# Late modulation vectors: per-feature columns by narrow matmuls instead of a masked row reduction

**Profile.** One profiled execution on the slowest core, in us unless ns is written; L12 is line 12 of the kernel. 1 busy time (PEld: TensorE's weight loads), 2 busy tenths in 40 slices (PEclk: granted clock), 3 DMA queues, 4 the chain that ended last, 5 costly groups with the idle time before them and its releaser, 6 DMA issues. The chain is left out here.

```text
span 3044.1 us, 28610 instructions
## 1 busy us (share of the span) xinstructions
PE 2742.9 (90%) x10136; PEld 1542.9 (51%) x10136; DVE 1463.3 (48%) x3094; ACT 541.1 (18%) x1215; POOL 723.0 (24%) x620
## 2 busy tenths in 40 slices
PE   6999999999998599959889987999899889888888
PEld 3445534456445333324435666888788733333333
DVE  1134301213012322232037379889798776777773
ACT  2033300011001011131136310111133500000004
POOL 0000000000000121210000026655486165555540
PEclk9999999999998799979999998999999999999998
DMA  5101251620123599951300229999999399999982
GB/s 212 55 28 57 88 230 63 241 80 34 56 111 129 236 420 394 384 194 63 118 14 1 92 90 326 411 402 400 408 371 381 120 383 413 414 413 412 413 360 117
DMA packets 142576, 695.23 MB, mean 228 GB/s; under 512 B 20466, under 2 KB 21874, under 8 KB 110578
## 3 DMA queue, kind: packets, MB, share of 16 engines
q1 hardware_dynamic: 59858, 409.35, 34.0%
q0 software_dynamic: 81792, 281.07, 23.7%
q10 hardware_dynamic: 800, 3.15, 0.3%
HBM read 702.93 MB, written 48.23 MB: 247 GB/s over the span
## 5 line engine op out<-in xcount | busy, mean ns | idle before, releaser
L512 PE MATMUL ps<-hT,pm_coef_table 128*128 128x256 f32 (+1 forms) x2432 | 509.3, 372 | 30.5 <-DVE hT L438 24.4
L2532 PE MATMUL ps<-hT 128*128 128x512 f32 x1024 | 461.8, 604 | 65.8 <-DVE hT L2813 43.0
L2381 POOL DMA_INDIRECT wring<-in_peer_u,pm_rows x256 | 348.0, 1359 | 678.0 <-DVEq L2759 459.6
L512 PEld LDWEIGHTS ps<-hT,pm_coef_table 128*128 128x128 f32 x2432 | 446.2, 193 | 87.7 <-issue 31.3
L512 PE MATMUL ps<-hT,wring 128*128 128x512 f32 (+2 forms) x976 | 412.2, 583 | 10.5 <-PEq L677 2.9
L2819 DVE SCALAR_TENSOR_TENSOR h_tok<-wring,pm_coef,h_tok 128x1024 f32<-128x1024 f32 x256 | 325.4, 1282 | 121.9 <-DMA wring<-in_peer_v,pm_rows 118.7
L2381 POOL DMA_INDIRECT wring<-in_peer_v,pm_rows x256 | 309.1, 1207 | 277.5 <-DVE h_tok L2819 231.2
L2532 PEld LDWEIGHTS ps<-hT 128*128 128x128 f32 x1024 | 189.8, 191 | 337.1 <-issue 238.4
L2641 DVE CUSTOM_DVE_ANT_0 wring<-wring,pm_coef_table 128x1024 f32<-128x1024 f32 x256 | 303.9, 1221 | 39.2 <-DMA wring<-in_peer_u,pm_rows 32.9
L512 PEld LDWEIGHTS ps<-hT,wring 128*128 128x128 f32 (+1 forms) x976 | 185.1, 191 | 231.7 <-issue 229.8
L1578 POOL COPY ex_idx<-row_token 128x1 uint32 (+1 forms) x24 | 4.4, 185 | 1146.3 <-PEq L1710 1014.9
(11 more groups left out here) (431 smaller groups left out, 2744.9 us busy)
## 6 DMA issues: line engine op xcount, KB each, us to landing
ex_gu<-in_experts SPq DMA_DIRECT2D x32, 2048.0 KB
pm_coef_table<-in_peer_uT SPq DMA_DIRECT2D x64, 1024.0 KB
hT<-in_peer_v SPq DMA_DIRECT2D x64, 1024.0 KB
ex_dn<-in_experts SPq DMA_DIRECT2D x48, 1024.0 KB
wring<-in_w_in SPq DMA_DIRECT2D x21, 2048.0 KB, 8.1
wring<-in_experts SPq DMA_DIRECT2D x16, 2048.0 KB
ada_w<-in_w_ada SPq DMA_DIRECT2D x12, 2048.0 KB
g_dram_out<-pm_coef_table SPq DMA_DIRECT2D x64, 256.0 KB
```

The lines of the kernel that those rows point to most:

```text
L512: mm = env.nc.tensor.matmul(out, w[:, k, lo:hi], rhs(k), start=(k == 0), stop=(k == KD - 1))
L2381: nc.gpsimd.indirect_dma_start(ring[n % RING], None, dram[name], bass.IndirectOffsetOnAxis(ap=rows[:, t, j:j + 1], axis=0)).then_inc(got[n ...
L2532: mm = nc.tensor.matmul(env.ps[:, OUT[k], :], W[n % 2][:, at:at + P], vr[p % 2][:, m % 2 * D + k % 2 * WBLK:m % 2 * D + (k % 2 + 1) * WBLK ...
```

**Timings so far.**

| what | value |
|---|---|
| device time, median of 3 runs | 3046.42 us (3045.88 to 3051.13) |
| time of the profiled execution | 3045.88 us |
| its span | 3044.1 us |
| TensorE (PE) busy | 2742.9 us, 90% |
| TensorE weight load (PEld) busy | 1542.9 us, 51% |
| VectorE (DVE) busy | 1463.3 us, 48% |
| ScalarE (ACT) busy | 541.1 us, 18% |
| GpSimd (POOL) busy | 723.0 us, 24% |
| mean TensorE clock granted, share of full speed | 0.958 |

**Reference program.**

```python
sh1, sc1, g1, sh2, sc2, g2 = jnp.split(
    (jax.nn.silu(c) @ w_ada[layer] + b_ada[layer])[:, None, :], 6, axis=-1)
...
hl = modulate(rmsnorm(h_lat, norm_mix[layer]), sh1, sc1)        # h * (1 + scale) + shift
l_gla, l_ret, l_mg, l_mr, _ = mixer_heads(hl, *mix_args, ctx_states, (rows, cols))
h_lat = h_lat + g1 * merge_branches(l_gla, l_ret, l_mg, l_mr, *merge_args)
h_lat = h_lat + g2 * hier_moe(modulate(rmsnorm(h_lat, norm_ffn[layer]), sh2, sc2), *moe_args)
```

**Patch.** The row that goes over to the columns is now used as the stationary operand of 32 matmuls with a two-column moving operand (`env.sel[:, P:P+2]`). Each gives the 128 features of one piece as a PSUM column for each of two vectors, all into one bank; VectorE adds the biases in one operation. Only the four gate blocks are still spread over all partitions; to each of those products a second matmul adds the bias, with a row of ones as its stationary operand and one partition of `brow` as its moving one, and VectorE copies the sum to the gates. The bias of the gates is loaded to one partition instead of 128. The identity products and reductions are gone. All eight row blocks are waited for ahead of the first of these matmuls. The stage takes 5 PSUM tiles for this instead of 8, so later products fall on other banks.

```diff
--- before.py
+++ after.py
@@ -262,19 +262,16 @@
         self.env, nc = env, env.nc
         self.w = st.enter_context(nc.sbuf_tensor(name + "_w", [P, 3, KD * WBLK], F32))
         self.row = st.enter_context(nc.sbuf_tensor(name + "_row", [P, ADA_LATER * WBLK], F32))
-        self.brow = st.enter_context(nc.sbuf_tensor(name + "_brow", [P, 2, D], F32))
-        self.diag = st.enter_context(nc.sbuf_tensor(name + "_diag", [P, 2, WBLK], F32))
+        self.brow = st.enter_context(nc.sbuf_tensor(name + "_brow", [1, 2 * D], F32))
         self.w_in, self.w0 = zip(*(env.again(f"table_in{n}", 32) for n in range(4)))
         self.b_in, self.b0 = env.again("proj_in", 16)
         self.cols_done, self.cols0 = env.again("ada_cols_done", 1)
-        self.diag_set, self.col_set = env.sem(name + "_diag_set"), env.sem(name + "_col_set")
         self.tiles = []
 
     def load(self, sp, first, last):
         env, nc = self.env, self.env.nc
         if first == 0:
-            nc.sync.dma_start(self.brow[:].rearrange("p g d -> p (g d)"),
-                              env.dram["b_gates"].broadcast_to([P, 2 * D])).then_inc(self.b_in, 16)
+            nc.sync.dma_start(self.brow[:], env.dram["b_gates"]).then_inc(self.b_in, 16)
         for n in range(first, last):
             if n >= 3:
                 product_done(env, sp, self.tiles[n - 3])
@@ -289,40 +286,37 @@
         product_done(env, v, t)
         env.nc.vector.tensor_copy(self.row[:, n * WBLK:(n + 1) * WBLK], env.ps[:, t[0], :]).then_inc(env.bank_free[t[0]], 1)
 
-    def columns_on_tensor(self, pe, t_bc):
+    def columns_on_tensor(self, pe, t_col, t_bc):
         env, nc = self.env, self.env.nc
-        for n, t in enumerate(t_bc):
-            evacuated(env, pe, self.tiles[n])
+        for t in self.tiles:
+            evacuated(env, pe, t)
+        bank_ready(env, pe, t_col)
+        for j in range(32):
+            mm = nc.tensor.matmul(env.ps[:, t_col[0], 2 * j:2 * j + 2], self.row[:, j * P:(j + 1) * P],
+                                  env.sel[:, P:P + 2], start=True, stop=True)
+        mm.then_inc(env.bank_full[t_col[0]], 1)
+        pe.wait_ge(self.b_in, self.b0 + 16)
+        for i, t in enumerate(t_bc):
             bank_ready(env, pe, t)
-            nc.tensor.matmul(env.ps[:, t[0], :], env.sel[:, 0:P], self.row[:, n * WBLK:(n + 1) * WBLK],
-                             start=True, stop=True).then_inc(env.bank_full[t[0]], 1)
-
-    def columns_on_vector(self, v, t_bc):
+            at = (0 if i < 2 else 3) * D + (i % 2) * WBLK
+            nc.tensor.matmul(env.ps[:, t[0], :], env.sel[:, 0:P], self.row[:, at:at + WBLK], start=True, stop=False)
+            nc.tensor.matmul(env.ps[:, t[0], :], env.ones[0:1, :], self.brow[0:1, i * WBLK:(i + 1) * WBLK],
+                             start=False, stop=True).then_inc(env.bank_full[t[0]], 1)
+
+    def columns_on_vector(self, v, t_col, t_bc):
         env, nc = self.env, self.env.nc
-        v.wait_ge(self.b_in, self.b0 + 16)
-        v.wait_ge(env.const_in, 48)
-        wide = [P, 4, P]
-        for n, t in enumerate(t_bc):
-            product_done(env, v, t)
-            if n // 2 in (0, 3):
-                gate, cs = n // 6, slice(n % 2 * WBLK, (n % 2 + 1) * WBLK)
-                nc.vector.tensor_tensor(env.gates[:, gate, cs], env.ps[:, t[0], :], self.brow[:, gate, cs],
-                                        ALU.add).then_inc(env.bank_free[t[0]], 1)
-                continue
-            i = n - 2
-            if i >= 2:
-                v.wait_ge(self.col_set, i - 1)
-            spread = self.diag[:, i % 2, :].rearrange("p (j q) -> p j q", q=P)
-            nc.vector.tensor_tensor(spread, env.ps[:, t[0], :].rearrange("p (j q) -> p j q", q=P),
-                                    env.ident[:].unsqueeze(1).broadcast_to(wide), ALU.mult).then_inc(env.bank_free[t[0]], 1)
-            evacuated(env, v, t)
-            nc.vector.reduce_sum(env.ada[:, 24 + 4 * i:28 + 4 * i, 0], spread, axis=AX.X).then_inc(self.col_set, 1)
-        v.wait_ge(self.col_set, 4)
-        nc.vector.tensor_tensor(env.ada[:, 24:40, 0], env.ada[:, 24:40, 0], col(env, "b_ada", 24, 16),
-                                ALU.add).then_inc(self.diag_set, 1)
-        v.wait_ge(self.diag_set, 1)
+        product_done(env, v, t_col)
+        nc.vector.tensor_tensor(
+            env.ada[:, 16:48, :], env.ps[:, t_col[0], 0:64].rearrange("p (j c) -> p j c", c=2),
+            col(env, "b_ada", 16, 32).unsqueeze(2).broadcast_to([P, 32, 2]), ALU.add).then_inc(
+            env.bank_free[t_col[0]], 1)
+        evacuated(env, v, t_col)
         nc.vector.scalar_tensor_tensor(env.gain[:, 2, :], env.ada[:, 32:40, 0], 1.0,
                                        col(env, "norm_ffn", 0, 8), ALU.add, ALU.mult).then_inc(self.cols_done, 1)
+        for i, t in enumerate(t_bc):
+            product_done(env, v, t)
+            nc.vector.tensor_copy(env.gates[:, i // 2, (i % 2) * WBLK:(i % 2 + 1) * WBLK],
+                                  env.ps[:, t[0], :]).then_inc(env.bank_free[t[0]], 1)
         v.wait_ge(self.cols_done, self.cols0 + 1)
 
 
@@ -905,7 +899,7 @@
         y_t.append(env.tile())
         if late and j + 8 - LATE0 < ADA_LATER:
             late.tiles.append(env.tile())
-    t_bc = env.tiles(ADA_LATER) if late else None
+    t_col, t_bc = (env.tile(), env.tiles(4)) if late else (None, None)
     y_t += env.tiles(4)
     b_y = [env.take_block(y_t[3]), env.take_block(y_t[7])]
     y_s, _ = env.again("br_merged", 0 if first else KD)
@@ -936,7 +930,7 @@
                         late.block_on_vector(v, n)
                 for j, t in enumerate(y_t):
                     if late and j == 4:
-                        late.columns_on_vector(v, t_bc)
+                        late.columns_on_vector(v, t_col, t_bc)
                     product_done(env, v, t)
                     evacuated(env, v, m_t[j])
                     out = yT[:, j, :] if first else merge[:, j, :]
@@ -959,7 +953,7 @@
                             late.block_on_tensor(pe, 4 * i + j - LATE0)
                 for i, b in enumerate(b_y):
                     if late and i == 1:
-                        late.columns_on_tensor(pe, t_bc)
+                        late.columns_on_tensor(pe, t_col, t_bc)
                     w = block_view(env, pe, b)
                     for j in range(4):
                         t = y_t[4 * i + j]
```

**After the run.** New time over old: 1.0063, so slower.

The changed kernel took 3067.44 us (median; 3066.08 to 3071.15), against 3047.41 us for the kernel before beside it: 20.0 us more. The ratio is 1.0063, interval [1.0051, 1.0075]. The span of its profiled execution was 3064.3 us, 20.2 us longer. Slower was the forecast, but the time lies outside the range given, 3053 to 3061.5 us, and the added time is 20.0 us where about 11 us were forecast.

The account below looks back on a forecast made before the run. TensorE's own sequence was taken to bound the gla branch stage: 10.3 us for narrow matmuls, 0 for wide ones, 1 to 2 us of low clock, about +11.5 us in sum; 3057.5 us predicted, range 3053 to 3061.5.

Parts of the forecast that it names:

- TensorE sets the pace of this stage, and the saved VectorE work is worth nothing: Gla branch stage: VectorE waits 4.36 us for TensorE, so removing its identity products, reductions and bias sums gives nothing back.
- The smaller bias load is worth nothing: Gla branch stage: no TensorE wait ended with a transfer, so loading less bias gives nothing back.
- 32 narrow matmuls, partly at half clock, take 10.3 us: Added on TensorE in the gla branch stage: 64 records, half at 1.2 GHz, about 3.9 + 6.4 = 10.3 us.
- The 16 wide records take 7.0 us as before, plus 1 to 2 us of low clock: Four spreading and four bias products: 16 records, difference 0; another 1 to 2 us if they start at low clock.
- Everything behind shifts whole: Stages behind the gla branch stage: a chain starting when it ends, so they shift by its whole added time, about +11.5 us.

**Why the prediction had the right sign and half the size.**

The main cause of the measured 20.0 us is work added on TensorE's own path, during which its granted clock falls to half. The change adds two kinds of matmul there: narrow ones with two moving columns, which make the columns, and bias products that contract over one partition, which add the gate bias. The narrow ones bring the clock down, and while the one-partition products take turns with full-height ones (over 128 partitions) it does not come back. In the changed kernel the granted clock was 0.50, 1.2 GHz, from about 475.2 to 502.5 us, while TensorE was busy without a pause. With the narrow matmuls alone, the stretch from the first changed matmul to the next projection, and that projection, took 10.3 us more than before, with the one-partition bias products alone 6.7 us more, and with both 21.7 us more: 4.7 us beyond their sum.

- **TensorE sets the pace of this stage, and the saved VectorE work is worth nothing: right.** VectorE waited for TensorE before and waits longer after: 4.36 us became 7.84 us at the first multiplication of the next projection. Before as after, it was through with the columns long before TensorE was through with the half projection behind them.
- **The smaller bias load is worth nothing: no sign against it.** The profile before has no wait of TensorE on a transfer in this stage. The load was not changed by itself.
- **32 narrow matmuls, partly at half clock, take 10.3 us: right in size, in part by luck, with 11.1 us measured.** Each such matmul is two records. The forecast took 0.12 us a record at full clock from the same form in the first modulation stage, and 0.2 us at half clock. The changed kernel has 0.11 and 0.21 us, with 39 of the 64 records behind the fall instead of the 32 assumed. The luck lies in two places: the 11 records behind the 0.2 us were identity products with 128 moving columns and not narrow ones, and where in the group the clock would fall was a guess. The terms also add up to 11.3 to 12.3 us, while the forecast time stands 11.1 us over the 3046.42 us before. The Trainium skill, page "TensorE: Matmul & The Clock Gate", section "What's actually happening", has the clock at 1.2 GHz as the state of an idle engine, with activity as what lifts it. In the changed kernel it also falls under an engine that is never idle: PE is busy for the whole of 472.5 to 503 us, and the measurement decides.
- **The 16 wide records take 7.0 us as before, plus 1 to 2 us of low clock: here the prediction failed.** They took 16.0 us instead of 6.87 us, 9.1 us more, and the projection behind them another 1.5 us. This group is the spreading products, at full height, and the bias products, over one partition, in turn. The forecast counted records of 512 columns as equal, whether they contract over 128 partitions or over one. At half clock a full-height record takes 0.85 us, so 16 would take 13.6 us; the other 2.4 us are the eight changes between heights, 0.3 us each (at full clock 0.19 us each). At such a change the next weight load starts only with its own matmul; between full-height records it runs under the record before. And the clock was not given back while the one-partition products took turns with the others. With the bias products at full height, and the bias loaded to all partitions for it, the wide records took 9.49 us, the clock came back among them, and the projection was not slowed at all. That single difference is worth 8.0 us of stretch and projection together.
- **Everything behind shifts whole: right within the scatter.** The stage grew by 21.7 us and the span by 20.2 us. Other stretches differ by some us either way between two executions, as the first matmul of this stretch does, which started 3.1 us later though of the work ahead of it only the load of the gate bias had changed.

The length of the weight loads explains none of the difference between heights; only where they start does, by the 2.4 us. The Trainium skill, the same page, section "LDWEIGHTS (loading the stationary operand)", says that the time of a load goes by its columns and not by its partitions. The trace agrees: 0.18 us for 1x128 and 0.19 us for 128x128, both at full clock.

What stays open is which property of a one-partition matmul matters for the clock. Zeros in the stationary operand are not it, since a full-height one with 127 zero partitions let the clock come back. Pauses are not needed for a fall: with the bias products all behind the spreading ones, the clock had come back to full and fell again under one-partition records 0.43 us apart. Whether in the changed kernel the one-partition records or the pauses at the eight changes kept the clock down is not separated, as full height removes both. Zeros in the moving operand, and heights between 1 and 128, were not tried.

**What to carry to other kernels.**

Count a matmul with very few moving columns or over very few partitions (two columns and one partition here) as a risk to the clock of all that follows, and look up the granted clock behind the nearest like group in the trace before you price it. When a bias must be added on TensorE, a full-height stationary operand padded with zeros can be cheaper than a one-partition one: the stretch and the projection behind it took 13.8 us over before instead of 21.7 us. Adding it on an engine that waits anyway is cheaper still by this measure, 10.3 us, though the medians of these two kernels, 3056.2 and 3057.17 us, do not tell them apart. Work moved from a waiting VectorE to a TensorE that never pauses costs its whole duration.

**What the runs showed of the hardware.**

- In these kernels the granted clock fell to 0.50 while TensorE was busy without a pause, in work of two kinds: 128x128 weights with 2 moving columns, and one-partition products of 512 columns, even back to back at 0.43 us each.
- A change between a full-height and a one-partition matmul cost 0.19 us at full clock and about 0.3 us at half, as the weight load did not start ahead of its matmul. Full-height records with changing weights showed no such cost.
- A narrow record with its own 128x128 weight load took 0.11 us at full clock and 0.21 us at half, start to start. At half clock that is what the identity products with 128 moving columns took too.
- The two kinds together cost more than the sum of each by itself (21.7 us against 10.3 + 6.7 us). Full-height and one-partition products in turn did not bring back the clock that the narrow ones had lost, in 16.0 us at 0.50 throughout, where full-height products alone had it back within 6.22 us.
